# A hybrid decoder layer on eight cores: the first pass goes block by block through keys, values and the first half of the pooled inputs

## What was changed

The list A1 no longer has a run of keys and values alone. Each of the 17 blocks goes through T, kv and the first u half in turn. In the queue of SyncE the store of the first four blocks' pooled inputs takes the place in the order that the later groups of four have.

```
     A1 = []
-    for b in range(6):
-        A1 += [("T", b), ("kv", b)]
-    for b in range(6):
-        A1 += [("u", 0, b)]
-    for b in range(6, NB):
+    for b in range(NB):
         A1 += [("T", b), ("kv", b), ("u", 0, b)]
     for b in range(NB):
         A1 += [("u", 1, b)]
...
                 if b + 2 < NB:
                     load_x(b + 2)
-                if b > 6 and (b - 1) % 4 == 3:
+                if b > 0 and (b - 1) % 4 == 3:
                     put_pooled(0, (b - 1) // 4)
...
                 half = p[1]
-                if half == 0 and b == 5:
-                    put_pooled(0, 0)
                 if half == 1 and b == 0:
```

## What the kernel has to compute

```
h = rmsnorm(x, norm_attn_pre)                        # x: 2176 rows x 2048 on each core
q, k, v, u, ga, gp = split(h @ w_in)                 # w_in: 2048 x 7680; k, v: 256 wide each, u: 1024 wide
a = windowed attention with sinks(q, k, v)           # window 128, 32 query heads, 4 key heads
p = pool_branch(u) * pool_scale                      # causal means over 2, 4, 8, 16 rows, then w_pool
x = x + rmsnorm((sigmoid(ga) * a + sigmoid(gp) * p) @ w_out, norm_attn_post)
h2 = rmsnorm(x, norm_mlp_pre)
y = x + rmsnorm(square(relu(h2 @ w_up)) @ w_down, norm_mlp_post)
# also returned: the last 128 rows of k and v, the last 15 rows of u
```

## The kernel as it stood

| | |
|---|---|
| time, 3 runs | 3739.96, 3795.09 and 4249.2 us, median 3795.09 |
| profiled execution, its time | 3749.04 us |
| its span | 3748.0 us (cores 3715.0 to 3748.0) |
| granted TensorE clock, mean of a core | 0.960 to 0.968 |
| TensorE matmul busy | 3322.7 us, 89% |
| VectorE, ScalarE busy | 1506.3 us (40%), 919.2 us (25%) |
| line 441, products of the first pass | 197.8 us busy, 51.8 us idle before them |

### Profiler output for the unedited kernel

One profiled execution on the slowest core, in us unless ns is written; L12 is line 12 of the kernel. 1 busy time (PEld: TensorE's weight loads), 2 busy tenths in 40 slices (PEclk: granted clock), 3 DMA queues, 4 the chain that ended last, 5 costly groups with the idle time before them and its releaser, 6 DMA issues.

```text
span 3748.0 us, 51789 instructions; the slowest of 8 cores (3715.0 to 3748.0 us)
## 1 busy us (share of the span) xinstructions
PE 3322.7 (89%) x19364; PEld 1647.7 (44%) x19364; DVE 1506.3 (40%) x2566; ACT 919.2 (25%) x2179; POOL 169.1 (5%) x301
## 2 busy tenths in 40 slices
PE   5837888988988896997999999999899999999983
PEld 2413444444444443443555555555444444444431
DVE  3411556656567563553222222222114335233445
ACT  2201445545445452222111111111120001200001
POOL 1000000000000000111000000000000000000011
PEclk9978999999999998998999999999999999999996
DMA  9375622324124106446444333445235345543568
GB/s 185 109 96 84 105 42 31 49 38 52 34 30 53 21 10 182 167 167 113 85 78 81 70 70 70 77 83 96 90 87 130 93 118 172 145 127 96 151 205 286
DMA packets 321602, 372.71 MB, mean 99 GB/s; under 512 B 54382, under 2 KB 279150, under 8 KB 309884
## 3 DMA queue, kind: packets, MB, share of 16 engines
q0 software_dynamic: 165200, 112.66, 23.1%
q1 hardware_dynamic: 156156, 256.73, 21.3%
HBM read 387.32 MB, written 107.47 MB: 132 GB/s over the span
## 4 chain that ended last, share of the span: by engine, by line
PE 75%; DVE 8%; DMA 6%; ACT 5%; issue 3%; another core or an unknown queue 2%; SPq 1%; DVEq 0%; ACTq 0%; POOL 0%; POOLq 0%
PE bank L1085 25%; PE bank L1215 24%; PE bank L642 13%; PE bank L1009 5%; PE bank L441 4%; ACT Sm L780 3%; DVE nm L865 2%; DVE Sm L862 2%; DMA f0b<-f0d 2%; ACT PT L791 1%; PE bank L686 1%; DMA wa<-w_in 1%; PE bank L630 1%; PE bank L718 1%
## 5 line engine op out<-in xcount | busy, mean ns | idle before, releaser
L1215 PE MATMUL bank<-wd,un 128*128 128x512 bf16 x4352 | 959.3, 384 | 44.4 <-DVE facc L1262 31.8
L1085 PE MATMUL bank<-hT,wu 128*128 128x436 bf16 (+1 forms) x5120 | 943.7, 348 | 14.3 <-DMA wu<-w_up 14.3
L642 PE MATMUL bank<-hT,ring 128*128 128x512 bf16 (+1 forms) x3840 | 757.3, 353 | 1.3 <-ACT pst L467 1.3
L1085 PEld LDWEIGHTS bank<-hT,wu 128*128 128x128 bf16 x5120 | 501.1, 98 | 456.7 <-issue 17.3
L1215 PEld LDWEIGHTS bank<-wd,un 128*128 128x128 bf16 x4352 | 429.3, 99 | 574.4 <-issue 73.8
L1262 DVE TENSOR_TENSOR facc<-bank,facc 128x512 f32<-128x512 f32 x476 | 326.0, 690 | 551.2 <-PE bank L1215 551.2
L1118 DVE TENSOR_TENSOR ut<-rt 128x436 bf16<-128x436 f32 (+1 forms) x320 | 195.7, 612 | 762.3 <-ACT rt L1102 762.3
L642 PEld LDWEIGHTS bank<-hT,ring 128*128 128x128 bf16 x3840 | 340.5, 100 | 335.0 <-issue 17.2
L1102 ACT ACTIVATE rt<-bank 128x436 f32<-128x436 f32 (+1 forms) x320 | 170.4, 533 | 793.1 <-PE bank L1085 793.1
L780 ACT ACTIVATE Sm<-Sm,nm 128x257 f32<-128x257 f32 x544 | 270.1, 498 | 370.6 <-DVE nm L865 370.6
L1009 PE MATMUL bank<-wo,mixT 128*128 128x512 bf16 x1088 | 242.4, 384 | 28.2 <-DMA wo<-wob 28.2
(11 more groups left out here) (105 smaller groups left out, 1483.0 us busy)
## 6 DMA issues: line engine op xcount, KB each, us to landing
un<-ud SPq DMA_DIRECT2D x64, 1024.0 KB, 5.6
ud<-ut SPq DMA_DIRECT2D x64, 544.0 KB, 3.2
wu<-w_up POOLq DMA_DIRECT2D x32, 1024.0 KB, 11.7
wd<-w_down POOLq DMA_DIRECT2D x16, 2048.0 KB, 15.7
ring<-w_in POOLq DMA_DIRECT2D x24, 1024.0 KB, 12.5
x1d<-xo SPq DMA_DIRECT2D x17, 1024.0 KB, 4.9
x1b<-x1d SPq DMA_DIRECT2D x17, 1024.0 KB, 12.0
xin<-xp SPq DMA_DIRECT2D x16, 1024.0 KB, 8.1
```

Of the source, the lines that this page charges most:

```text
L642: ins = nc.tensor.matmul(out, lhsT=ring[:, slot(n), k, cl * 128:(cl + 1) * 128], rhs=hT[:, k, tok], start=(k == 0), stop=(k == 15))
L1085: ins = nc.tensor.matmul(bank[n % 6][:, 0:w], lhsT=wu[:, fp % NW, k, f * 128:(f + 1) * 128], rhs=hT[:, k, t0:t0 + w], start=(k == 0), stop ...
L1215: ins = nc.tensor.matmul(bank[m % 8][:], lhsT=un[:, i % 4, k, (b - b0) * 128:(b - b0 + 1) * 128], rhs=wd[:, n % 2, k, q * 512:(q + 1) * 51 ...
```

## Expected

TensorE, in strict list order, bounds the first 100 us: a 7.7 us wait, a 3.5 us product and five block cycles start block 6 4.6 to 7.9 us late. Profiled 3749 becomes 3756, with scatter 3760 us, range 3738 to 3808.

## On the chip

Change in run time: +0.37%.

With six runs of each order, the kernel before has a median of 3742.26 us and the changed kernel one of 3754.05 us. The ratio of the times is 1.0037, with a 95% interval of 1.0022 to 1.0052: the change makes the kernel slower. The two medians lie 11.8 us apart, and the ratio is worth 13.8 us (8.2 to 19.5 us, the interval times 3742.26). That is within 2%, inside the predicted range of times, and more than the 7 us that the prediction's sum came to.

A forecast was written before the change was run, and what follows sets the result against it.

The forecast's parts named there:

- the prediction's sum: Start of block 6's transposes: 104.4 to 107.7 us instead of 99.85, a loss of 4.6 to 7.9 us.
- the wait: Before block 0's first pooled-input product: TensorE stops at 39.1 us for about 7.7 us, until the second panel lands.
- the length of the product behind the wait: Block 0's first product with the second panel: about 3.5 us, so block 1's transposes begin near 50.4 us.
- the cycle of a block: Interleaved blocks 1 to 5: 10.8 to 11.5 us each, read from later blocks; five take 54 to 57.3 us.
- waits for late x blocks: First blocks of the kernel before: a little time lost, which the new order's slower demand should hide; no separate size.
- the stop near block 16: A 74.18 us wait for small stores, claimed to move along with the block and not absorb the loss.
- the number that was given: End-to-end time: 3760 us as likeliest, range 3738 to 3808 us, within 2% at 0.94.
- an allowance of 4 us for scatter: End-to-end time: the scatter of measured times upward, put on top of about 3756 us to give 3760 us.

## Review

### Why the prediction was right in its mechanism and wrong in its numbers

**Main cause, shown.** The changed order wants the second weight panel right after the first product, and that panel lands at about 47 us. TensorE works strictly in the order of the list, so it stands 7.76 us from 39.3 us on, on the slowest core (7.7 us in the mean of eight), and then runs one product at the lower clock. The kernel came out slower by a ratio of 1.0037 (1.0022 to 1.0052). With the changed order kept and only the early use of the panel taken away (block 0's first half was multiplied with the panel that was already there and pooled with the identity), the ratio was 1.0001 (0.9990 to 1.0012), and block 6's transposes began at 98.5 us instead of 108.3. That ratio comes from other rounds than the changed kernel's. In those same rounds the new order with only the store of pooled inputs put back, which keeps the wait, had a mean span of the eight cores 7.8 us longer than the kernel without the early use (standard error 1.7).

**Right: the wait.** A stop of about 7.7 us was forecast, from the issue of the panel at 3.5 us and a landing time of 43.3 us. Measured were 7.76 us, and 43.5 us of landing. That it fits to a tenth is partly luck, as the eight cores' waits lie between 6.7 and 10.0 us.

**Wrong: the length of the product behind the wait.** About 3.5 us were put in for it, and block 1 was to begin near 50.4 us. It took 5.95 us at a granted clock of 0.60, and block 1 began at 53.11 us. The mean over eight cores was 5.85 us. The clock had fallen from full speed to the lower level of 1.2 GHz in the wait, and needed most of a product to come back. With two products more of block 0 with the first panel put into the wait as filler, the same product took 3.61 us on every core. The Trainium skill, page "TensorE: Matmul & The Clock Gate", Part 1: The HAM clock gate, says that the hardware sets the clock by how busy the array has lately been. The trace agrees: after the idle wait 5.95 us, after filler work 3.61 us. The trace of the kernel before had a warning, which was not carried over. Its very first product, after 16.09 us of idle time, took 6.03 us:

```profile
33.23 6.03 PE L441 MATMUL bank<-wa,hT 128*128 128x512 bf16 x16 [16.09 <-DMA wa<-w_in]
```

The record of the granted clock reads 1.00 there, so for this product the clock as the cause is inferred from the duration and not shown.

**Right: the cycle of a block.** 10.8 to 11.5 us were forecast for each of five blocks. It was (108.3 - 52.6) / 5 = 11.1 us in the mean. That mean hides two lengths, 10.8 us (10.6 for the first cycle) and 12.5 us. The longer cycle has one product of 5.30 us in place of 3.61, as here on the changed kernel's slowest core:

```profile
85.26 1.06 PE L419 MATMUL bank<-identb,hn 128*128 128x128 bf16 x16
88.49 5.30 PE L435 MATMUL bank<-wa,hT 128*128 128x512 bf16 x16 [2.17 <-DVE hT L502]
...
97.75 1.06 PE L419 MATMUL bank<-identb,hn 128*128 128x128 bf16 x16
```

Both lengths stand in the later blocks of the kernel before as well, and the forecast's 11.5 us was their average. So interleaving costs nothing of its own: the same transposes, products and waits for hT are done in both orders.

**The sum.** Forecast was a loss of 4.6 to 7.9 us at block 6; measured were 9.0 us in the mean of the cores. Its terms are 7.7 us of waiting and 2.2 us of slow product (5.85 less 3.61), less 0.7 us because the very first product began earlier in this execution of the changed kernel (33.2 against 33.9 us), and less 0.2 us that is not accounted for. TensorE's waits for late x blocks, up to 0.9 us on a core in the kernel before, are gone as forecast. Without the 2.2 us of slow product the loss at block 6 would have lain inside the forecast. The claim that the stop near block 16 moves along and absorbs nothing held: it was 73.92 us, against 74.18 before. With the second panel loaded still later, block 6 began a further 6.7 us later, and the ratio rose to 1.0055 (1.0033 to 1.0076).

**Wrong: the number that was given.** The argument foretold a slower kernel, by 7 us, from the profiled 3749 to 3756 us, and then 3760 us with an allowance of 4 us for scatter, which no row sized. But the median known then was 3795.09 us. Set beside it, 3760 us reads as a kernel 35 us faster, which is the opposite of the argument. With more runs the kernel before stood at 3742.26 us; the change moved it to 3754.05 us, 11.8 us up, by a ratio worth 13.8 us (8.2 to 19.5), about twice the 7 us of the sum. The step that failed is the link from an increment to a time: the text did not say which of three scattered times it was adding to. What it put the likeliest loss at, 7 us, also lies below the measured interval; of its terms the product behind the wait was mis-sized, 3.5 us for a measured 5.85. That 3754.05 us falls into the stated range of 3738 to 3808 us says little, since that range also held the time of the kernel before.

**Open.** The middle of the interval, 13.8 us, is above the 9.0 us seen at block 6. The 9.0 us lie in the interval, and the stretch between block 16 and the attention stage scatters by 7 us from execution to execution for all the orders tried (151.8 to 159.2 us), so a further 4.8 us can't be given a cause. The new place of the store of pooled inputs is not the cause of the loss: with the store put back alone, block 6 began at 108.7 us, and the mean span of the eight cores was 10.5 us (standard error 1.9) over that of the kernel before in the same rounds. The ratio of the slowest core's times alone, 1.0016 (0.9987 to 1.0045), would not have told. A small part, of a few us, can't be excluded, as the changed kernel was not run in these rounds.

### What to carry to other kernels

When weights arrive one after another at the start, order the first work by their landing times: put only as much work of the first panel ahead as covers the gap to the second. Here this was one block more, 7 us of work for a wait of 7.7 us: with it block 6 began at 99.9 us, as good as with the six blocks ahead (99.3 us). Price such a wait together with the product after it, which ran 2.2 us longer at the lower clock. And tie a small forecast to a ratio, not to one of several scattered times.

### What was not expected of the hardware

A wait of 7.76 us was enough to cost TensorE its clock, while waits of 0.93 and 1.81 us before the same product left it at 3.61 us (0.93 with the filler work, 1.81 with two blocks of keys and values first), and so did one of 2.44 us on another core. Short waits do not leave it safe either: after waits of 2.16 us for hT some products took 5.30 us and others 3.61 us, in the interleaved order a slow one in every third or fourth block.

Loading the 1.1 MB of constants and history (as they stand in SBUF) ahead of the second panel made the product with it begin at 54.05 us instead of 47.10. Meanwhile the third panel landed earlier: 64.7 us after issue with the change, 61.3 us with the second panel later, against 74.2 us before. The likely reason, argued and not tried by itself: between 40 and 70 us the kernel before issued four x loads (at 44.9, 52.2, 60.9 and 66.8 us), each released by TensorE's progress, the changed one two (58.4 and 68.9 us), and the one with the second panel later a single one (65.6 us). The kernels between fit this order: with no early use of the second panel, or two blocks of keys and values first, two or three loads were issued in that time and the third panel took 66.2 to 70.9 us on the eight cores, against 74.2 to 77.0 with four.
